# A macaron decoder trunk: two constant loads of the first feed-forward in other chunks, and one more row block turned by VectorE

## The chip, the cores and the metric

One core of one Trainium2 chip runs the whole program. The metric is the device time of one execution in microseconds (us). Three runs of the kernel before took 1083.89, 1084.0 and 1087.99 us; the median is 1084.0 us.

## The reference

The kernel computes a trunk of two layers on 256 positions of width 1024, all in float32. Each layer is

```
x = x + 1/2 * SwiGLU_1(RMSNorm(x))
h = RMSNorm(x);  pool | q | kv | k_rope | gate_logits = h @ W_in
    A = causal pooling mixer with windows 2/4/8/16, a map per group, a scale per channel, projected
    B = latent attention with 8 heads and rotary keys, projected
x = x + (sigmoid(g_A) * A + sigmoid(g_B) * B) @ W_out
x = x + 1/2 * SwiGLU_2(RMSNorm(x))

swiglu(h) = (silu(h @ W_gate) * (h @ W_up)) @ W_down        D_MODEL 1024, D_FF 2816
```

and a last RMSNorm follows. The change lies in the feed-forwards (there are four: two in each of two layers), and in two tables that the mixer of the first layer reads much later: the matrix of the pooling windows, and the bias of the gates.

## The kernel before, in words

**Precision.** Float32 products are made of three TensorE passes: every operand is split into a high part (ScalarE copies it, rounded) and a low part (VectorE subtracts the high part from the value). TensorE then multiplies high by high, high by low and low by high (`passes`, lines 1775 to 1777). So each weight group of 128 x 2048 numbers passes through three buffers: `raw` (loaded by SP), `w_hi` (ScalarE, line 728) and `w_lo` (VectorE, line 1131). There are three slots of each. A slot is loaded again when VectorE has split it.

**A feed-forward.** The 2816 hidden channels are cut into 11 chunks of 256. For a chunk j, TensorE first multiplies the normed input by the chunk's up and gate columns (`up_rows`, two row blocks of 128 positions, 24 matmuls each). ScalarE takes the silu of the gate half (line 818), VectorE multiplies it with the up half (`hidden_rows`, line 1353). The result, 128 x 256 for each row block, has to be transposed before it can be multiplied by the chunk's down weights. For the nine chunks 0 to 8 the down product uses a scheme with seven block products in place of eight (`seven`, in the groups FIRST, SECOND and THIRD): it needs the four transposed tiles as they are (`plainA`), four sums of them (`addA`, `sumA`), the plain down weights (`plainB`) and sums of these (`addB`, `sumB`). Work on chunk j and on the down product of chunk j - 1 alternate on TensorE: up rows 0, FIRST, up rows 1, SECOND, the transposes of chunk j, THIRD.

**How a chunk is transposed.** In the chunks 2 to 9 the second row block is transposed by TensorE (`turn_hidden`, line 1874, two transposes) and copied out of PSUM by ScalarE (`copy_hidden`, line 833). The first row block takes another way: VectorE transposes it in blocks of 32 x 32 (`turn_blocks`, line 1359), SP stores the 128 KB to a buffer in DRAM called `hid_blocks` (`store_hidden`, line 503) and, when the store has landed, issues four loads of 32 KB that bring the blocks back to their places (`fetch_hidden`, line 511). ScalarE's `plainA` and VectorE's `addA` of that chunk wait for all four (the semaphore `hid_moved`). In chunks 0, 1 and 10 TensorE transposes both row blocks (four transposes) and ScalarE makes both copies (lines 830 and 833); in chunk 1 the first of these copies counts `hid_moved` up in place of the four loads.

**Order.** Every engine runs its own list in order; there is no scheduler. On SP the list of a feed-forward is: up weights of chunks 0 and 1, down weights of chunk 0, up weights of chunk 2, down weights of chunk 1 (`load_seven`, line 497), and then for each j from 3: the two halves of chunk j's up weights (lines 484 and 491), the store of chunk j - 1, the down weights of chunk j - 1, the four fetches. On ScalarE a turn of the loop is `plainA`, `plainB` (lines 853, 854), `sumA`, silu of row block 0, `sumB` (line 859), the split of an up group, silu of row block 1, the split of the other up group, the copy of the transposed block. On VectorE it is `addA`, `plainA`, `plainB`, `sumA`, product of row block 0, `turn_blocks`, `addB`, `sumB`, half a split, product of row block 1, the other half, a split.

**GpSimd in the first feed-forward.** It waits until the products of the fourth chunk have been made, and then issues loads from `load_tables` on its own DMA queue: rotary frequencies, positions, the causal mask, the pooling windows (`window`, 768 KB), inverse counts and scales. In `rotary_angles` it makes the angles of the rotary embedding in 27 small steps, and after every third step it waits for one more product of VectorE. The loop over `unit` goes through the same eight steps twice. The function `rest` then begins with two broadcasts of the gate bias, one for each row block (`gates[:, t, :]`, 1 MB written each), released when ScalarE has split the down weights of the last chunks but two and but one; a second layer does the same.

Of the kernel before, what the change touches and what calls it, by code (L numbers as in the profile page):

```python
# [159 lines left out]
def trunk(nc, x_in, positions, gains, ffn1_up, ffn1_down, w_in, b_gate, pool_maps, pool_scale,  # L160
          w_pool_proj, q_latent_norm, w_uq, kv_latent_norm, w_ukv, w_attn_proj, w_out,
          ffn2_up, ffn2_down, c_causal, c_window, c_inv_count, c_rotary, out):
    with ExitStack() as ctx:
# [120 lines left out]
        hid_copied = event("hid_copied", 2 * (SEVEN + 1))  # L284
        hid_turned, hid_stored = event("hid_turned", 2 * (SEVEN - 1)), event("hid_stored", 2 * (SEVEN - 1) * 16)
        hid_moved = event("hid_moved", 2 * SEVEN * MOVED)
# [187 lines left out]
        def _(sp):  # L474
# [25 lines left out]
            def store_hidden(L, f, j):  # L500

                sp.wait_ge(hid_turned.sem, hid_turned.upto(L, f * (SEVEN - 1) + j - 1))
                sp.dma_start(hid_blocks.rearrange("m i r e -> (i r) m e"),
                             silu_sb[:, 0, :].rearrange("p (m e) -> p m e", m=BLOCKS)).then_inc(hid_stored.sem, 16)

            def fetch_hidden(L, f, j):

                sp.wait_ge(hid_stored.sem, hid_stored.upto(L, (f * (SEVEN - 1) + j - 1) * 16))
                for m in range(BLOCKS):
                    dst = hidT[m * BLOCK:(m + 1) * BLOCK, 0, :].rearrange("r (i e) -> r i e", i=BLOCKS)  # L510
                    sp.dma_start(dst, hid_blocks[m].rearrange("i r e -> r i e")).then_inc(hid_moved.sem, 16)
# [13 lines left out]
            def ffn(L, f):  # L525
# [13 lines left out]
                load_up(L, f, q0 + 2, 0, 2, 1)  # L539
                load_seven(L, f, q0 + 2, 1)  # L540
                with nc.sync.Fori(3, NCH) as j:
                    load_up(L, f, q0 + j - 1, 2, j, 0)
# [20 lines left out]
        def _(pool):  # L563
# [10 lines left out]
            def load_tables():  # L574
# [8 lines left out]
                pool.dma_start(causal[:, P:], c_causal).then_inc(const_landed, 16)  # L583
                pool.dma_start(window[:, :], c_window.bitcast(F32R)).then_inc(const_landed, 16)
                broadcast(inv_count[:, :], c_inv_count, const_landed)
# [31 lines left out]
            def rotary_angles():  # L617
# [4 lines left out]
                for t in range(TB):  # L622
                    cols = slice(QUAD + t * HALF, QUAD + (t + 1) * HALF)
                    tensor(angle[:, cols], freq[:, cols], pos_col[:, t:t + 1].to_broadcast([P, HALF]), ALU.mult)

                for unit in (1024.0, 1.0):
                    scalar(turns, angle, 1.0 / (2 * np.pi * unit), ALU.mult, ROUND, ALU.add)
                    scalar(turns, turns, -ROUND, ALU.add)
                    for c in TWO_PI:
                        scalar(product, turns, -c * unit, ALU.mult)  # L630
                        tensor(angle, product, angle, ALU.add)
# [38 lines left out]
            def rest(L):  # L670

                for t in range(TB):
                    pool.wait_ge(plainB_hi.sem, plainB_hi.upto(L, SEVEN - TB + t))
                    broadcast(gates[:, t, :], b_gate[bass.ds(L, 1), :], bias_landed)
# [44 lines left out]
        def _(act):  # L719
# [104 lines left out]
            def copy_hidden(L, f, j):  # L824
# [3 lines left out]
                act.wait_ge(hid_tr.sem, hid_tr.upto(L, f * NCH + j + 1))  # L828
                if isinstance(j, int):
                    first = act.activation(hid_rows[0], tile_rows(psum[:, tr_bank(j), :], 0), ACT.Copy)  # L830
                    if j:
                        first.then_inc(hid_moved.sem, MOVED)
                act.activation(hid_rows[1], tile_rows(psum[:, tr_bank(j), :], 1), ACT.Copy).then_inc(hid_copied.sem, 1)
# [289 lines left out]
        def _(dve):  # L1123
# [338 lines left out]
            def ffn(L, f):  # L1462
# [13 lines left out]
                sumB_half(L, f, 0, 0)  # L1476
                hidden_product(L, f, 1)
                sumB_half(L, f, 0, 1)
# [293 lines left out]
        def _(pe):  # L1772
# [97 lines left out]
            def turn_hidden(L, f, j):  # L1870
                wait(act_done, L, (f * NCH + j) * TB + TB)
                for t in range(TB) if isinstance(j, int) and not 2 <= j < NCH - 1 else (1,):
                    for k in range(KCH):
# [389 lines left out]
```

## Time and profile before

| | |
|---|---|
| median of 3 runs | 1084.0 us |
| profiled execution | 1084.53 us |
| its span, first to last instruction | 1082.8 us |
| TensorE matmul busy | 1072.5 us (99%) |
| VectorE busy | 906.6 us (84%) |
| ScalarE busy | 649.3 us (60%) |
| GpSimd busy | 78.5 us (7%) |
| DMA traffic | 215.78 MB, 199 GB/s over the span |
| chain that ended last, by engine | PE 90%, ACT 3%, DVE 3%, DMA 2%, issue 2% |

The engines are named as in the profile: PE is TensorE, DVE is VectorE, ACT is ScalarE, POOL is GpSimd, SP is the engine that issues most DMAs; SPq and POOLq are the DMA issues of SP and GpSimd. A chain that is TensorE for 90% says that TensorE sets the time nearly everywhere. Matmuls are pipelined, so a row of one matmul shows 0.39 us while the next one starts 0.23 us after it. "Landing" is the time from the issue of a DMA to its semaphore. In the lists of instructions the words in square brackets give how long the engine was idle ahead of the instruction, and what ended the idle time.

### The profile page before, as it was taken

To read this page: it belongs to the slowest core of one execution; us is meant where nothing else is said; L and a number is where in the kernel's file an instruction comes from. 1 tells how busy PE (TensorE), PEld (TensorE's weight loads), DVE (VectorE), ACT (ScalarE), POOL (GpSimd) and SP (SyncE) were. 2 spreads that over 40 slices of the span, in tenths; PEclk is the share of its full clock that TensorE was granted. 3 is DMA by queue.
4 is the path that set the end of the run, shared out by engine and by line. 5 is a ranking of instruction groups with operands and counts; after the bars stand their busy time and mean duration, and the time that the engine had idled before them with its cause. 6 is when DMAs were issued, how large, how long until landed. Compare 5 with 4: busy or idle time off the path is not lost.

```text
span 1082.8 us, 15616 instructions
## 1 busy us (share of the span) xinstructions
PE 1072.5 (99%) x5212; PEld 894.3 (83%) x5212; DVE 906.6 (84%) x1247; ACT 649.3 (60%) x881; POOL 78.5 (7%) x102
## 2 busy tenths in 40 slices
PE   9999999999999999999999999999999999999997
PEld 6887778988988888888888888888899888888886
DVE  6999988766897699999889999986679877999996
ACT  6655655656964565655665655645569446665664
POOL 0034410100200000000000000001002000000000
PEclk9999999999999999999999999999999999999999
DMA  9577695653555557666647668848445555666761
GB/s 297 182 249 234 186 313 189 233 169 124 165 172 180 189 171 236 192 221 222 206 149 227 191 217 279 264 140 277 147 133 167 193 171 161 213 204 209 232 193 75
DMA packets 175420, 215.78 MB, mean 199 GB/s; under 512 B 40536, under 2 KB 138912, under 8 KB 174864
## 3 DMA queue, kind: packets, MB, share of 16 engines
q1 hardware_dynamic: 172928, 205.55, 58.9%
q0 software_dynamic: 2144, 9.12, 2.5%
q8 instruction: 28, 0.46, 0.2%
q10 hardware_dynamic: 304, 0.53, 0.1%
q14 instruction: 16, 0.13, 0.0%
HBM read 209.79 MB, written 5.24 MB: 199 GB/s over the span
## 4 chain that ended last, share of the span: by engine, by line
PE 90%; ACT 3%; DVE 3%; DMA 2%; issue 2%; POOL 0%; SPq 0%; DVEq 0%; ACTq 0%; POOLq 0%
PE psum L1775 28%; PE psum L1777 28%; PE psum L1776 28%; PE psum L1793 2%; PE psum L1874 1%; DMA raw<-ffn_up_dram 1%; DVE w_lo L1131 1%; ACT w_hi L728 1%; ACT xs L930 1%; DMA scores<-hid_blocks 1%; PE psum L1866 1%; DVE xs L1131 0%; PE psum L2092 0%; PE psum L2227 0%; DVE small_T L1131 0%
## 5 line engine op out<-in xcount | busy, mean ns | idle before, releaser
L1131 DVE TENSOR_TENSOR w_lo<-raw,w_hi 128x512 fp32r<-128x512 f32 (+4 forms) x282 | 412.8, 1490 | 76.7 <-ACT w_hi L728 75.4
L1775 PE MATMUL psum<-w_hi,xT 128*128 128x512 f32 (+2 forms) x984 | 383.0, 389 | 0.0
L1777 PE MATMUL psum<-w_hi,xT 128*128 128x512 f32 (+2 forms) x984 | 379.3, 385 | 0.0
L1776 PE MATMUL psum<-w_lo,xT 128*128 128x512 f32 (+2 forms) x984 | 378.8, 385 | 0.0
L728 ACT ACTIVATE w_hi<-raw 128x2048 fp32r<-128x2048 f32 (+5 forms) x166 | 282.6, 1708 | 72.7 <-PE psum L1777 66.9
L1775 PEld LDWEIGHTS psum<-w_hi,xT 128*128 128x128 f32 x984 | 184.7, 188 | 39.5 <-DVE w_lo L1131 1.2
L1777 PEld LDWEIGHTS psum<-w_hi,xT 128*128 128x128 f32 x984 | 184.7, 188 | 37.0
L1776 PEld LDWEIGHTS psum<-w_lo,xT 128*128 128x128 f32 x984 | 184.9, 188 | 34.7 <-issue 0.2
L859 ACT ACTIVATE oT<-xs 128x1024 fp32r<-128x1024 f32 x72 | 76.5, 1062 | 86.0 <-DVE xs L1131 86.0
L818 ACT ACTIVATE scores<-psum,stat 128x256 f32<-128x256 f32 x88 | 40.9, 469 | 86.1 <-PE psum L1777 84.9
L1131 DVE TENSOR_TENSOR oT<-xs,oT 128x1024 fp32r<-128x1024 f32 x72 | 87.8, 1223 | 0.0
L1775 PE MATMUL psum<-w_hi,small_T 128*128 128x512 f32 x172 | 68.3, 397 | 2.4 <-DVE w_lo L1131 2.4
L1777 PE MATMUL psum<-w_hi,small_T 128*128 128x512 f32 x172 | 67.1, 390 | 0.0
L1776 PE MATMUL psum<-w_lo,small_T 128*128 128x512 f32 x172 | 67.0, 390 | 0.0
L1353 DVE SCALAR_TENSOR_TENSOR scores<-psum,stat,scores 128x256 f32<-128x256 f32 x88 | 42.0, 481 | 29.7 <-ACT scores L818 29.4
L1775 PE MATMUL psum<-oT,small_T 128*128 128x512 f32 x144 | 59.4, 413 | 0.0
L1777 PE MATMUL psum<-oT,small_T 128*128 128x512 f32 x144 | 56.5, 392 | 0.0
L1776 PE MATMUL psum<-oT,small_T 128*128 128x512 f32 x144 | 56.2, 390 | 0.0
L842 ACT ACTIVATE small_T<-scores 128x256 fp32r<-128x256 f32 x80 | 29.0, 410 | 42.6 <-PE psum L1777 35.5
L1131 DVE TENSOR_TENSOR xs<-raw,xs 128x512 f32<-128x512 f32 x72 | 50.3, 698 | 2.3
L787 ACT ACTIVATE xT<-psum 128x512 fp32r<-128x512 f32 x28 | 16.8, 599 | 49.8 <-PE psum L1793 49.8
L1131 DVE TENSOR_TENSOR xs<-raw 128x1024 f32<-128x1024 f32 x36 | 42.7, 1187 | 0.0
(238 smaller groups left out, 1406.2 us busy)
## 6 DMA issues: line engine op xcount, KB each, us to landing
raw<-ffn_up_dram SPq DMA_DIRECT2D x170, 512.0 KB, 4.9
raw<-ffn_down_dram SPq DMA_DIRECT2D x44, 1024.0 KB, 5.0
raw<-w_in_dram SPq DMA_DIRECT2D x20, 1024.0 KB, 5.2
raw<-w_attn_proj_dram SPq DMA_DIRECT2D x8, 1024.0 KB, 5.0
raw<-w_out_dram SPq DMA_DIRECT2D x8, 1024.0 KB, 5.0
raw<-w_uq_dram SPq DMA_DIRECT2D x8, 576.0 KB, 4.1
hid_blocks<-scores SPq DMA_DIRECT2D x32, 128.0 KB, 2.0
scores<-hid_blocks SPq DMA_DIRECT2D x128, 32.0 KB, 4.2
```

The source lines that it names most:

```text
L728: last = act.activation(dst(w_hi[:, r, :]), src(raw[:, r, :] if room is None else room), ACT.Copy)
L787: act.activation(dst, src, ACT.Copy).then_inc(done.sem, 1)
L818: act.activation(silu_sb[:, t, :], psum[:, gu_bank(j, t), 0:CH], ACT.Silu, scale=rstd(t)).then_inc(silu_done.sem, 1)
L842: last = act.activation(tile_rows(small_T[:, 0, 0:N512], t), hid_rows[t], ACT.Copy)
L859: act.activation(tsum_hi[:, cols], tsum[:, cols], ACT.Copy).then_inc(sumB_hi.sem, 1)
L930: last = act.activation(rope_rows(p)[1][i * HALF:(i + 1) * HALF], psum[(i ^ 1) * HALF:((i ^ 1) + 1) * HALF, 2 + QRO, 0:S], ACT.Copy)
L1131: return dve.tensor_tensor(dst, a, b, ALU.subtract)
L1353: dve.scalar_tensor_tensor(out=act_sb[:, t, :], in0=psum[:, gu_bank(j, t), CH:2 * CH], scalar=rstd(t), in1=silu_sb[:, t, :], op0=ALU.mult, ...
L1775: nc.tensor.matmul(dst, a_hi, b_hi, start=first, stop=False)
L1776: nc.tensor.matmul(dst, a_hi, b_lo, start=False, stop=False)
L1777: return nc.tensor.matmul(dst, a_lo, b_hi, start=False, stop=last)
L1793: last = nc.tensor.transpose(dst[:, k * P:(k + 1) * P], src[:, k * P:(k + 1) * P], ident[:, :])
```

## The change

It has two parts. In the first feed-forward of the first layer, GpSimd issues the load of `window` after the fifth step of `rotary_angles` and no longer in `load_tables`, and it issues the gate bias of row block 1 at the start of the second turn of the loop over `unit` and no longer in `rest` (the second layer keeps both broadcasts in `rest`). In all four feed-forwards, the first row block of chunk 1 goes the way that chunks 2 to 9 take: VectorE turns it between the products of the two row blocks, SP stores and fetches it after the down weights of chunk 1 and ahead of the up weights of chunk 3; TensorE makes two transposes there in place of four, and ScalarE one copy in place of two.

```diff
--- before.py
+++ after.py
@@ -282,7 +282,7 @@
         hid_hi = event("hid_hi", 2)
         hid_lo = event("hid_lo", 2)
         hid_copied = event("hid_copied", 2 * (SEVEN + 1))
-        hid_turned, hid_stored = event("hid_turned", 2 * (SEVEN - 1)), event("hid_stored", 2 * (SEVEN - 1) * 16)
+        hid_turned, hid_stored = event("hid_turned", 2 * SEVEN), event("hid_stored", 2 * SEVEN * 16)
         hid_moved = event("hid_moved", 2 * SEVEN * MOVED)
         hid_blocks = nc.dram_tensor("hid_blocks", (BLOCKS, BLOCKS, BLOCK, KCH * BLOCK), F32, kind="Internal").ap()
         plainA_hi, plainA_lo = event("plainA_hi", 2 * (SEVEN + 1)), event("plainA_lo", 2 * (SEVEN + 1))
@@ -499,13 +499,13 @@
 
             def store_hidden(L, f, j):
 
-                sp.wait_ge(hid_turned.sem, hid_turned.upto(L, f * (SEVEN - 1) + j - 1))
+                sp.wait_ge(hid_turned.sem, hid_turned.upto(L, f * SEVEN + j))
                 sp.dma_start(hid_blocks.rearrange("m i r e -> (i r) m e"),
                              silu_sb[:, 0, :].rearrange("p (m e) -> p m e", m=BLOCKS)).then_inc(hid_stored.sem, 16)
 
             def fetch_hidden(L, f, j):
 
-                sp.wait_ge(hid_stored.sem, hid_stored.upto(L, (f * (SEVEN - 1) + j - 1) * 16))
+                sp.wait_ge(hid_stored.sem, hid_stored.upto(L, (f * SEVEN + j) * 16))
                 for m in range(BLOCKS):
                     dst = hidT[m * BLOCK:(m + 1) * BLOCK, 0, :].rearrange("r (i e) -> r i e", i=BLOCKS)
                     sp.dma_start(dst, hid_blocks[m].rearrange("i r e -> r i e")).then_inc(hid_moved.sem, 16)
@@ -538,6 +538,8 @@
                 load_up(L, f, q0 + 1, 2, 2, 0)
                 load_up(L, f, q0 + 2, 0, 2, 1)
                 load_seven(L, f, q0 + 2, 1)
+                store_hidden(L, f, 1)
+                fetch_hidden(L, f, 1)
                 with nc.sync.Fori(3, NCH) as j:
                     load_up(L, f, q0 + j - 1, 2, j, 0)
                     load_up(L, f, q0 + j, 0, j, 1)
@@ -581,7 +583,6 @@
                 with nc.allow_non_contiguous_dma(reason="256 positions"):
                     pool.dma_start(pos_col_i[:, :], positions.rearrange("b (t p) -> p (b t)", p=P)).then_inc(pos_landed, 16)
                 pool.dma_start(causal[:, P:], c_causal).then_inc(const_landed, 16)
-                pool.dma_start(window[:, :], c_window.bitcast(F32R)).then_inc(const_landed, 16)
                 broadcast(inv_count[:, :], c_inv_count, const_landed)
                 with nc.allow_non_contiguous_dma(reason="1024 scales"):
                     pool.dma_start(pscale[:, :, :], pool_scale.rearrange("l (g p) -> p l g", p=P)).then_inc(const_landed, 16)
@@ -623,7 +624,10 @@
                     cols = slice(QUAD + t * HALF, QUAD + (t + 1) * HALF)
                     tensor(angle[:, cols], freq[:, cols], pos_col[:, t:t + 1].to_broadcast([P, HALF]), ALU.mult)
 
+                pool.dma_start(window[:, :], c_window.bitcast(F32R)).then_inc(const_landed, 16)
                 for unit in (1024.0, 1.0):
+                    if unit == 1.0:
+                        broadcast(gates[:, 1, :], b_gate[0:1, :], bias_landed)
                     scalar(turns, angle, 1.0 / (2 * np.pi * unit), ALU.mult, ROUND, ALU.add)
                     scalar(turns, turns, -ROUND, ALU.add)
                     for c in TWO_PI:
@@ -670,6 +674,8 @@
             def rest(L):
 
                 for t in range(TB):
+                    if L == 0 and t:
+                        continue
                     pool.wait_ge(plainB_hi.sem, plainB_hi.upto(L, SEVEN - TB + t))
                     broadcast(gates[:, t, :], b_gate[bass.ds(L, 1), :], bias_landed)
                 pool.wait_ge(plainB_hi.sem, plainB_hi.upto(L, SEVEN))
@@ -826,10 +832,8 @@
                 if not (isinstance(j, int) and j == 0):
                     act.wait_ge(plainA_lo.sem, plainA_lo.upto(L, f * (SEVEN + 1) + j))
                 act.wait_ge(hid_tr.sem, hid_tr.upto(L, f * NCH + j + 1))
-                if isinstance(j, int):
-                    first = act.activation(hid_rows[0], tile_rows(psum[:, tr_bank(j), :], 0), ACT.Copy)
-                    if j:
-                        first.then_inc(hid_moved.sem, MOVED)
+                if isinstance(j, int) and j == 0:
+                    act.activation(hid_rows[0], tile_rows(psum[:, tr_bank(j), :], 0), ACT.Copy)
                 act.activation(hid_rows[1], tile_rows(psum[:, tr_bank(j), :], 1), ACT.Copy).then_inc(hid_copied.sem, 1)
 
             def plainA(L, f, d):
@@ -1474,7 +1478,9 @@
                 sumA(L, f, 0)
                 addB_second(L, f, 0)
                 sumB_half(L, f, 0, 0)
-                hidden_product(L, f, 1)
+                hidden_rows(L, f, 1, 0)
+                turn_blocks(L, f, 1)
+                hidden_rows(L, f, 1, 1)
                 sumB_half(L, f, 0, 1)
                 split(L, q0 + 1, 2)
                 split(L, q0 + 2, 0)
@@ -1869,7 +1875,7 @@
 
             def turn_hidden(L, f, j):
                 wait(act_done, L, (f * NCH + j) * TB + TB)
-                for t in range(TB) if isinstance(j, int) and not 2 <= j < NCH - 1 else (1,):
+                for t in range(TB) if isinstance(j, int) and j in (0, NCH - 1) else (1,):
                     for k in range(KCH):
                         last = nc.tensor.transpose(psum[:, tr_bank(j), k * S + t * P:k * S + (t + 1) * P],
                                                    act_sb[:, t, k * P:(k + 1) * P], ident[:, :])
```

## Rows read from the trace of the kernel before

**Rows 1.** The page, busy time of each engine.

```profile
PE 1072.5 (99%) x5212; PEld 894.3 (83%) x5212; DVE 906.6 (84%) x1247; ACT 649.3 (60%) x881; POOL 78.5 (7%) x102
```

**Rows 2.** Timeline of ScalarE, first silu of a chunk: start, duration, instruction, idle before.

```profile
42.49 0.48 ACT L818 ACTIVATE scores<-psum,stat 128x256 f32<-128x256 f32 x1 [1.91 <-PE psum L1777]
...
74.64 0.47 ACT L818 ACTIVATE scores<-psum,stat 128x256 f32<-128x256 f32 x1 [2.31 <-PE psum L1777]
...
107.24 0.48 ACT L818 ACTIVATE scores<-psum,stat 128x256 f32<-128x256 f32 x1 [2.19 <-PE psum L1777]
...
173.88 0.47 ACT L818 ACTIVATE scores<-psum,stat 128x256 f32<-128x256 f32 x1 [2.30 <-PE psum L1777]
...
399.31 0.48 ACT L818 ACTIVATE scores<-psum,stat 128x256 f32<-128x256 f32 x1 [1.93 <-PE psum L1777]
...
527.22 0.47 ACT L818 ACTIVATE scores<-psum,stat 128x256 f32<-128x256 f32 x1 [2.30 <-PE psum L1777]
```

**Rows 3.** Timeline of TensorE: FIRST's first matmul (157.68, 399.18), and a chunk's transposes.

```profile
157.68 0.47 PE L1775 MATMUL psum<-w_hi,small_T 128*128 128x512 f32 x1 [1.99 <-DVE w_lo L1131]
...
391.65 0.60 PE L1874 MATMUL psum<-ident,scores 128*128 128x128 f32 x4
...
399.18 0.50 PE L1775 MATMUL psum<-w_hi,small_T 128*128 128x512 f32 x1
```

**Rows 4.** Timeline of ScalarE, plainA of two chunks.

```profile
153.47 0.73 ACT L842 ACTIVATE small_T<-scores 128x256 fp32r<-128x256 f32 x2 [4.14 <-DMA scores<-hid_blocks]
...
393.84 0.73 ACT L842 ACTIVATE small_T<-scores 128x256 fp32r<-128x256 f32 x2 [0.81 <-PE psum L1777]
```

**Rows 5.** Timeline of GpSimd, the issues that move and the steps around them.

```profile
71.60 0.55 POOL L584 DMA_DIRECT2D window<-c_window_dram  x1
...
81.31 0.29 POOL L612 TENSOR_SCALAR gates<-gates 128x128 f32<-128x128 f32 x1
...
101.17 2.22 POOL L612 TENSOR_SCALAR gates<-gates 128x128 f32<-128x128 f32 x1
...
141.31 1.24 POOL L566 DMA_DIRECT2D gates<-b_gate_dram  x2 [4.83 <-issue]
```

**Rows 6.** DMA issues at 144.03, 71.39, 387.61, 84.3 and 567.38: size, us to landing.

```profile
raw<-ffn_down_dram SPq DMA_DIRECT2D x1, 1024.0 KB, 8.5
...
raw<-ffn_up_dram SPq DMA_DIRECT2D x1, 512.0 KB, 11.3
...
raw<-ffn_down_dram SPq DMA_DIRECT2D x1, 1024.0 KB, 4.9
...
scores<-hid_blocks SPq DMA_DIRECT2D x1, 32.0 KB, 2.5
...
raw<-ffn_down_dram SPq DMA_DIRECT2D x1, 1024.0 KB, 5.5
```

**Rows 7.** By line: all 32 stores (L503), then all 128 fetches (L511).

```profile
DMA to landing us min/median/max: 1.9/2.0/6.7
...
DMA to landing us min/median/max: 1.9/4.2/7.9
```

**Rows 8.** Timeline of SP: a fetch of four, and the second feed-forward's down load.

```profile
82.90 1.76 SPq L511 DMA_DIRECT2D scores<-hid_blocks  x4
...
387.61 0.37 SPq L497 DMA_DIRECT2D raw<-ffn_down_dram  x1
```

**Rows 9.** Timeline of VectorE: the products of chunk 1, and a turn.

```profile
389.01 0.88 DVE L1353 SCALAR_TENSOR_TENSOR scores<-psum,stat,scores 128x256 f32<-128x256 f32 x2 [0.35 <-ACT scores L818]
...
400.34 0.45 DVE L1359 STREAM_TRANSPOSE scores<-scores 128x256 f32<-128x256 f32 x1
```

**Rows 10.** Windows: length, busy us (instructions) of PE, PEld, DVE, ACT, POOL; clock, DMA share, GB/s.

```profile
142.00:146.00 4.00, 4.00 (x20) 3.29 (x19) 3.93 (x5) 3.23 (x3) 0.54 (x1) 1.00 0.92 265
392.00:394.00 2.00, 2.00 (x11) 1.47 (x10) 2.00 (x2) 0.82 (x3) 0.00 (x0) 1.00 0.01 2
```

## The prediction

> **What bounds the kernel now.** I read four views in this order: the busy shares, the start times of the same operation from chunk to chunk, TensorE's own late starts, and then the DMAs behind them. The busy shares [rows 1] say that TensorE is busy for 99% of the span, so an edit can pay only where it shortens TensorE's work or one of its few gaps, and it costs wherever it opens a gap. To find gaps I compared the four feed-forwards. In each, ScalarE's silu of the first row block of a chunk (L818) serves as a marker. From the third chunk to the last one it takes 527.22 - 399.31 = 127.91 us in the second feed-forward, but 173.88 - 42.49 = 131.39 us in the first [rows 2]. The first feed-forward is therefore 3.48 us worse than it could be, and the other three have nothing to win in those chunks.
>
> Where do the 3.48 us sit? The largest piece is one matmul at 157.68, which waited 1.99 us on VectorE [rows 3]; behind VectorE stands ScalarE at 153.47, which had waited 4.14 us for the hidden blocks to come back from DRAM [rows 4]. Those were late because GpSimd had issued two gate-bias broadcasts at 141.31 [rows 5], 1 MB each, and the 1 MB load of down weights at 144.03 took 8.5 us beside them [rows 6] (first row), against 4.9 us for the same load in the second feed-forward [rows 6] (third row). I take 2.1 us for it, the 1.99 us of the row and 0.1 us of restart (the matmul that comes first after a wait is followed a little later than usual). A second piece is between 74.64 and 107.24: 32.60 us for two chunks, against 2 x 127.91 / 8 = 31.98 in the second feed-forward [rows 2], so 0.6 us. GpSimd issued its table loads around 71.60, where the window table stands [rows 5], and the up-weight load issued at 71.39 took 11.3 us [rows 6] (second row). The other 0.8 us are small and not touched by any edit.
>
> **The change, part by part.**
>
> *One bias broadcast less at 141.31: gain 2.1 us.* The edit leaves one 1 MB broadcast there. From 142 to 146 the queues moved 265 GB/s x 4 us = 1.06 MB [rows 10] (first row), so one broadcast alone is through by 146, while the down load, whose bytes start about 1 us after its issue at 144.03 (an estimate: half of what a lone store takes [rows 7]), would be held up by at most 1 us, and the fetch behind it as much. How late may a fetch be? The down load came 8.5 - 4.9 = 3.6 us late and ScalarE with it, so on time it would have started at 149.9; TensorE lost 2.1 us of the 3.6, so 1.5 us are covered, and 1 us fits. If the delay is only halved, to 1.8 us, 0.3 us of the stall stay. Bounds: 1.5 to 2.2 us.
>
> *The moved bias broadcast: 0.* It is issued when GpSimd's second round of angle steps begins, ahead of the operation at 101.17 [rows 5]. It then runs beside up-weight loads only; one of those has to be 11.3 us long before it tells, and then by 0.6 us for two chunks, as at 71.39. GpSimd's own steps behind it move by one issue, 0.6 us, and are gated by the products anyway. Bounds 0 to 0.3 us of loss.
>
> *The window table, from 71.60 to about 81.3: gain 0.5 us.* 768 KB leave the place where the 11.3 us load stood; a part of its 6 us of excess over the 4.9 us of a load alone [rows 6] (third row) would do, since all its excess cost 0.6 us. What is late next there is the store of the hidden blocks, 6.7 us at its longest [rows 7]; it is queued behind that load and gains with it. In the new place, ahead of the operation at 81.31 [rows 5], the table runs beside the tail of a down load and a fetch, which have 1.5 us of cover. Bounds: 0.7 us of gain to 0.5 us of loss.
>
> *Two transposes less on TensorE, one copy less on ScalarE: 0.* Four transposes take 0.60 us [rows 3] (second row), two of them at most 0.3 us, so in four feed-forwards at most 1.2 us. I book none of it, because TensorE will wait a few microseconds later for something that does not move with it; it is worth up to 1.2 us only if that wait stays away.
>
> *The second chunk's first row block through DRAM: loss 5.8 us.* This is the edit that matters. Before, TensorE transposed both blocks and ScalarE copied them, and ScalarE began to use them at 393.84 [rows 4]. Now VectorE turns the first one, SP stores it (128 KB) and then, after the store has landed, issues four fetches; both ScalarE (plain operands, and the weight pieces queued behind them) and VectorE (the sums) wait for all four. Step by step in the second feed-forward:
> - VectorE's first product starts at 389.01 [rows 9] (first row). In an ordinary chunk a turn takes 0.45 us [rows 9] (second row), and it starts 0.52 us after the product ahead of it, which takes about 0.48 us, so it ends at 389.98, and SP stores at 390.0. SP is free: it issued the down load at 387.61 [rows 8].
> - A store takes 2.0 us in the median, 1.9 at best and 6.7 behind a stretched load [rows 7] (first row). Here it is queued behind that down load, which lands at 387.61 + 4.9 = 392.5 [rows 6, 8], so I give it 392.8; left alone it would land at 392.0.
> - Four fetches take SP 1.76 us to issue [rows 8], the last one starting 1.4 us after the first, at 394.2. A fetch takes 1.9 to 7.9 us, 4.2 in the median [rows 7] (second row), but the median stands behind a down load issued just before; at 84.3, with that load nearly done, the last took 2.5 us [rows 6] (fourth row). Here the queues are empty, share 0.01 from 392 to 394 [rows 10] (second row). I take 2.1 us: landed at 396.3.
> - From ScalarE's first read of the fetched blocks to TensorE's matmul is 157.68 - 153.47 = 4.21 us when all wait for them [rows 3, 4]: TensorE starts at 400.5 instead of 399.18 [rows 3] (third row), 1.3 us late.
>
> The same offsets hold in each feed-forward (product to down load issue, 1.4 us), except that in the third one the down load takes 5.5 us [rows 6] (fifth row), 0.6 us more. Sum: 4 x 1.3 + 0.6 = 5.8 us. Bounds: with a lone store and the best fetch, 390.0 + 2.0 + 0.05 + 1.4 + 1.9 + 4.2 = 399.6, a loss of 0.4 us. VectorE's extra 0.5 us for the turn costs about as much by itself, because the weight piece that it splits next is what TensorE waits for after that, but the two don't add: the fetch is the later one. With a store landed at 392.9 and a fetch of 2.5 us: 392.95 + 1.4 + 2.5 + 4.2 = 401.1, a loss of 1.9 us. So 1.6 to 7.6 us in all.
>
> The Trainium skill ("DMA: Bandwidth & Descriptors", section "Anatomy of one DMA — SWDGE (gpsimd) path") gives about 2.0 us fixed plus the bytes over 436 GB/s for each DMA. By that rule the store would take 2.3 us and a fetch 2.1 us, TensorE would be 0.9 us late, and the sum of this part 3.5 us; the trace's own stores behind a load are longer than that rule, which counts no queue.
>
> *Sum.* 5.8 - 2.1 - 0.5 = +3.2 us. The profiled execution took 1084.53 us (span 1082.8), so it would become 1087.7; the median of the runs is 0.5 us lower, and for it I say 1087.2 us.
>
> **The rivals.**
> 1. *The round trip is nearly hidden.* The store overtakes the tail of the down load and the fetches take 1.9 us: 0.4 us per feed-forward, 1.6 us in all, and the full gains, 2.2 and 0.7 us: 1084.0 - 1.3 = 1082.7 us. For it: there is no traffic after 392. Against it: the stores that follow a load end after it.
> 2. *Clearly slower.* The fetches take the ordinary 4 us also here: landed at 394.2 + 4.0 = 398.2, TensorE at 402.4, 3.2 us per feed-forward, 12.8 us in all, less 2.6: 1094.2 us. It decides once the last fetch lands after 397.0 (8.0 us in four feed-forwards, 5.4 us net). For it: the median of 4.2 us. Against it: nothing is queued ahead of these fetches.
> 3. *The moved window table hits its new place.* It is issued beside a fetch, on another queue; if it takes half the rate, down load and fetch land 2.2 us late, 0.7 us past their cover, and the 0.5 us gain is lost as well: 1087.2 + 1.1 = 1088.3 us. The Trainium skill (same page, section "Queues, rings and completion order") says that a DMA engine alternates between its queues packet by packet, so a load of GpSimd does not stand behind those of SP but shares with them; the 8.5 us load agrees.
> 4. *All helps and nothing waits.* The 3.48 us of the first feed-forward and the 1.2 us of transposes: 1084.0 - 4.7 = 1079.3 us. That is the most the rows can give, and it needs a round trip shorter than any row shows.
>
> **How the numbers follow.** Forecast 0.50, rival 1 0.22, rival 2 0.13, rival 3 0.12, rival 4 0.03. A measurement of this kernel tells 0.5%, 5.4 us, from no change: below 1078.6 is faster, above 1089.4 slower. Faster: even rival 4 stays inside, so 0.03. Slower: rival 2, and the upper ends of the forecast and of rival 3 (7.6 - 2 = +5.6): 0.20. Within: 0.77. The range takes in rival 1 and rival 3 with their spread and leaves out rival 2: 1082.3 to 1091.0.
>
> **What would show it.** TensorE's first matmul on the turned rows of the second chunk starts some 11.5 us after VectorE's first product of that chunk (10.17 us now), idle about 1.3 us, released by VectorE behind ScalarE behind the fetch; ScalarE's wait there names the hidden blocks. The store takes 2.8 us, each fetch about 2. In the first feed-forward the idle of 1.99 us at the ninth chunk is gone, and the load of 11.3 us is below 8. The prediction is wrong if ScalarE's wait at the second chunk still ends with TensorE, if the fetches take 4 us, or if the stall of the ninth chunk stays.

## The result, and the profile after

The changed kernel took 1087.61 us (median of 20 runs, 1086.88 to 1089.81) against 1084.49 us for the kernel before in the same series (20 runs, 1083.56 to 1088.29). The ratio is 1.0026, with a 95% interval of 1.0019 to 1.0034: slower by some 3 us, and inside the 0.5% that I had set as the bound of no change. The profiled execution took 1087.26 us, with a span of 1085.5 us against 1082.8 us.

The page of the changed kernel, busy time of each engine, answers to [rows 1]. It shows that TensorE works no longer than before, so the added time is idle time:

```profile
PE 1072.4 (99%) x5204; PEld 894.1 (82%) x5204; DVE 908.8 (84%) x1251; ACT 647.9 (60%) x877; POOL 78.2 (7%) x102
```

Eight transposes of TensorE and four copies of ScalarE are gone, four turns of VectorE have come. The second chunk of the second feed-forward, where the prediction was worked out, reads as follows. VectorE's timeline (start, duration, instruction, idle before; answers to [rows 9]):

```profile
388.69 0.48 DVE L1357 SCALAR_TENSOR_TENSOR scores<-psum,stat,scores 128x256 f32<-128x256 f32 x1 [0.35 <-ACT scores L824]
389.20 0.45 DVE L1363 STREAM_TRANSPOSE scores<-scores 128x256 f32<-128x256 f32 x1
389.57 0.44 DVE L1357 SCALAR_TENSOR_TENSOR scores<-psum,stat,scores 128x256 f32<-128x256 f32 x1
389.94 1.21 DVE L1135 TENSOR_TENSOR oT<-xs,oT 128x1024 fp32r<-128x1024 f32 x1
391.30 2.29 DVE L1135 TENSOR_TENSOR w_lo<-raw,w_hi 128x2048 fp32r<-128x2048 f32 x1 [0.15 <-DVE oT L1135]
...
397.94 1.83 DVE L1135 TENSOR_TENSOR w_lo<-raw,w_hi 128x512 fp32r<-128x512 f32 x2 [0.33 <-ACT w_hi L858]
```

SP's timeline, then the landing of the store issued at 389.68 and of the last fetch at 393.9 (size, us to landing; answers to [rows 6 to 8]):

```profile
387.29 0.37 SPq L497 DMA_DIRECT2D raw<-ffn_down_dram  x1
389.68 0.37 SPq L503 DMA_DIRECT2D hid_blocks<-scores  x1
392.54 1.75 SPq L511 DMA_DIRECT2D scores<-hid_blocks  x4
...
hid_blocks<-scores SPq DMA_DIRECT2D x1, 128.0 KB, 2.8
...
scores<-hid_blocks SPq DMA_DIRECT2D x1, 32.0 KB, 1.8
```

And ScalarE's first read of the fetched blocks, and TensorE's two waits (answers to [rows 3, 4]):

```profile
395.71 0.72 ACT L846 ACTIVATE small_T<-scores 128x256 fp32r<-128x256 f32 x2 [3.52 <-DMA scores<-hid_blocks]
...
393.64 0.50 PE L1781 MATMUL psum<-w_hi,xT 128*128 128x512 f32 x1 [0.54 <-DVE w_lo L1135]
...
399.82 0.50 PE L1781 MATMUL psum<-w_hi,small_T 128*128 128x512 f32 x1 [0.45 <-DVE w_lo L1135]
```

The turn is issued, stored, fetched and waited for as the steps of the prediction say: ScalarE now waits for the hidden blocks (3.52 us, where it waited 0.81 us for TensorE), and TensorE is idle twice, 0.54 us at the up rows of the third chunk and 0.45 us at the seven products. The second of these waits goes back to the fetch: VectorE's split at 397.94, which TensorE waits for, had itself waited 0.33 us for ScalarE's `plainB`, and that follows the read of the fetched blocks.

The markers of [rows 2], the silu of each chunk, say how much each stretch lost. I give the shift of the changed kernel's marker against the one of before, at the edges of each stretch (my subtraction):

| stretch (times of before) | shift at its start and end, us | change, us |
|---|---|---|
| up to the first silu | 0 to 0.46 | +0.46 |
| second chunk, first feed-forward | 0.46 to 1.45 | +0.99 |
| 74.64 to 107.24 (the window table's old place) | 1.45 to 1.05 | -0.40 |
| 139.76 to 164.76 (the bias broadcasts) | 1.06 to -0.34 | -1.40 |
| second chunk, second feed-forward | -0.33 to 0.62 | +0.95 |
| second chunk, third feed-forward | 0.50 to 1.48 | +0.98 |
| second chunk, fourth feed-forward | 1.53 to 2.64 | +1.11 |

The four second chunks make +4.03 us, the two stretches in the first feed-forward -1.80 us. With the 0.46 us at the start that is +2.7 us, the difference of the spans. The first silu came between 17.3 and 18.4 us in the profiles of the eleven other kernels, with every kind of edit, so I take those 0.46 us for the scatter of the start.

The stall of the ninth chunk is smaller but still there. TensorE's timeline of the changed kernel, and the down load issued beside the one broadcast that is left:

```profile
157.33 0.47 PE L1781 MATMUL psum<-w_hi,small_T 128*128 128x512 f32 x1 [0.57 <-DVE w_lo L1135]
```

```profile
raw<-ffn_down_dram SPq DMA_DIRECT2D x1, 1024.0 KB, 7.2
```

### The profile page after: what moved, and what is told of

It is laid out like the page before. It is cut to its first block, busy times and chain, and to the rows that moved or that the text cites. A ratio compares the mean times of both kernels' runs of the same rounds, so it can differ in the third digit from the quotient of the medians.

```text
span 1085.5 us, 15620 instructions
## 1 busy us (share of the span) xinstructions
PE 1072.4 (99%) x5204; PEld 894.1 (82%) x5204; DVE 908.8 (84%) x1251; ACT 647.9 (60%) x877; POOL 78.2 (7%) x102
## 4 chain that ended last, share of the span: by engine, by line
PE 87%; ACT 4%; DVE 3%; DMA 2%; issue 2%; SPq 1%; POOL 0%; ACTq 0%; DVEq 0%; POOLq 0%
PE psum L1781 28%; PE psum L1783 27%; PE psum L1782 27%; PE psum L1799 2%; DMA scores<-hid_blocks 1%; DVE w_lo L1135 1%; DMA hid_blocks<-scores 1%; PE psum L1880 1%; ACT w_hi L734 1%; ACT xs L934 1%; PE psum L1872 1%; SPq L511 1%; DVE xs L1135 0%; ACT w_hi L858 0%; PE psum L2098 0%
```

## The experiments

Ten kernels were run in three series, and each series had its own runs of the kernel before, whose median was 1083.97, 1085.0 and 1084.64 us. The first four kernels share one series, the next three another, the last three a third. The changed kernel was in none of them, so where a kernel is compared with it, the ratios to before are compared. The theory: two parts that add, a loss at the second chunks made of VectorE's turn (0.45 us each) and the round trip through DRAM (the rest), and a gain from one broadcast less.

**e1: GpSimd's part alone.** The changed kernel with everything about the second chunk put back.

```diff
-                hidden_rows(L, f, 1, 0)
-                turn_blocks(L, f, 1)
-                hidden_rows(L, f, 1, 1)
+                hidden_product(L, f, 1)
...
-                store_hidden(L, f, 1)
-                fetch_hidden(L, f, 1)
```

> Only GpSimd's two loads are moved; the second chunk is turned as before. Theory (two parts that add): the silu marker of the first feed-forward came back 1.8 us in the profile of the change (0.4 us near the old place of the window table, 1.4 us near the bias broadcasts), so this kernel is 1.8 us faster than before, ratio 0.9983, and its second chunks look as before. Rival (the parts are coupled, since the moved loads meet shifted chunks only when the second chunk is later): a gain below 1 us. Both leave the 0.57 us of TensorE idle in the ninth chunk of the first feed-forward.

Measured: 1082.42 us against 1083.97 us, ratio 0.9985 (0.9976 to 0.9994). From before the first chunks to the end its profile gained 2.3 us (shift 0.78 to -1.56), all of it in the first feed-forward, 2.2 us of it at the broadcasts, where TensorE had no wait at all. The gain is there without the second chunk's edit, as the theory says. The interval (0.65 to 2.6 us) does not exclude the rival's "below 1 us"; that is left to the markers and to e7, e8 and e10. The missing 0.57 us of idle was foretold by neither side, and e10 takes it up. And one wait is new. TensorE, in the chunk behind the window table's new place (issued at 82.25):

```profile
91.72 0.47 PE L1779 MATMUL psum<-w_hi,small_T 128*128 128x512 f32 x1 [0.42 <-DVE w_lo L1135]
```

**e2: the second chunk's row block alone.** The kernel before with that part of the diff.

> Only the second chunk's first row block goes through DRAM; GpSimd's loads stand as before. Theory: each feed-forward loses 0.94 to 1.1 us, 4.0 us in all, ratio 1.0037; in each, TensorE is idle twice, 0.54 us and about 0.5 us. Rival: the 0.46 us by which the profile of the change was late already ahead of its first chunk belong to the change, then 4.5 us and a first silu 0.46 us later than before.

Measured: 1087.39 us, ratio 1.0031 (1.0020 to 1.0042). The second chunks lost 0.86, 0.95, 1.03 and 0.83 us, 3.7 us in all, with the same two waits in each (0.54 to 0.73 us, then 0.29 to 0.50 us). Its first silu is at 17.82, 0.21 us later than before, so the rival about the start falls. Its profile has something more: after TensorE's 1.85 us of idle in the ninth chunk, the granted clock went down. Windows of e2 (length; busy us and count of PE, PEld, DVE, ACT, POOL; granted clock; DMA share; GB/s):

```profile
158.00:160.00 2.00, 2.00 (x8) 1.64 (x8) 1.97 (x4) 0.00 (x0) 0.01 (x1) 0.81 0.95 262
160.00:162.00 2.00, 2.00 (x6) 1.52 (x6) 1.93 (x4) 1.30 (x2) 0.00 (x0) 0.50 0.78 231
162.00:164.00 2.00, 2.00 (x9) 1.60 (x8) 2.00 (x2) 0.99 (x2) 0.00 (x0) 0.83 0.51 72
```

The same windows of the kernel before, which had been idle for 1.99 us at the same matmul, show no fall:

```profile
158.00:160.00 2.00, 2.00 (x10) 1.67 (x9) 1.97 (x4) 0.00 (x0) 0.00 (x0) 1.00 1.00 339
160.00:162.00 2.00, 2.00 (x10) 1.65 (x9) 1.93 (x4) 1.47 (x2) 0.00 (x0) 1.00 0.57 176
```

In e2 the engine ran at its lower level, 1.2 GHz, for some 3 us, six matmuls in 2 us in place of ten, and lost 1.7 us by it between the markers at 156 and 164. The profiled execution took 1089.09 us, 1.7 us over the median of its kernel, so I take the fall for a property of this execution and not of the edit. In e3, idle for 1.83 us at the same matmul, the clock stayed at 1.00.

**e3: the turn alone.** The kernel before with a VectorE turn between the two products of the second chunk, whose result nobody uses.

```diff
-                hidden_product(L, f, 1)
+                hidden_rows(L, f, 1, 0)
+                turn_blocks(L, f, 1)
+                hidden_rows(L, f, 1, 1)
```

> The kernel before with one more VectorE turn of 0.45 us between the two products of the second chunk, whose result nobody uses; transposes, copies, stores and fetches as before. It prices VectorE's share. Theory: VectorE has no slack there (the matmul at 393.52 waited for its split), so TensorE starts 0.4 to 0.5 us later after the seven products, 1.6 to 2.0 us in all, ratio 1.0017, and there is one idle of about 0.3 us and not two. Rival: the cover is real, the turn costs under 0.5 us in all, and the whole loss is the round trip.

Measured: 1085.51 us, ratio 1.0013 (1.0004 to 1.0022), which is 1.4 us. By the markers each second chunk lost 0.41, 0.43, 0.45 and 0.47 us, 1.8 us in all. TensorE's timeline in the second feed-forward: one wait, and none at the seven products.

```profile
394.12 0.50 PE L1777 MATMUL psum<-w_hi,xT 128*128 128x512 f32 x1 [0.32 <-DVE w_lo L1131]
...
399.78 0.50 PE L1777 MATMUL psum<-w_hi,small_T 128*128 128x512 f32 x1
```

So the turn has no cover: its 0.45 us reach TensorE whole. The row also prices the two transposes saved. With them saved the same wait is 0.54 us, without them 0.32 us, so the saving of 0.22 us has become idle time. In the next wait, at the seven products, it can't show either, since that one goes back to the fetch.

**e4: a small down load ahead of the store.** The changed kernel; of the down weights of the second chunk a quarter of the columns is loaded, the rest of that operand is left out.

```diff
+                n = D // 4 if isinstance(j, int) else D
-                sp.dma_start(raw[:, 1, :].rearrange("p (k n) -> p k n", k=KCH),
+                sp.dma_start(raw[:, 1, :].rearrange("p (k n) -> p k n", k=KCH)[:, :, 0:n],
```

> The changed kernel with a quarter of the down weights of the second chunk loaded (256 KB in place of 1 MB; the rest of that operand is left out, the work on it is done). Theory (the store stands behind the down load in SP's queue): the store lands 2.0 us after its issue and not 2.8, the fetches are 0.8 us earlier, the second idle of TensorE (0.45 to 0.6 us) goes and the first (0.54 us) stays: about 2 us faster than the changed kernel, 1085.6. Rival (a store to DRAM takes 2.8 us there whatever is ahead of it): store 2.8 us, 1087.6.

Measured: 1084.08 us, ratio to before 1.0000 (0.9991 to 1.0010). That is 1.5 us better than the 1085.6 us expected; 0.5 us of it is the level of the series (1083.97 us for the kernel before, against 1084.49 us where the changed kernel was measured). The landings of the down load and of the store in the second feed-forward:

```profile
raw<-ffn_down_dram SPq DMA_DIRECT2D x1, 256.0 KB, 2.6
...
hid_blocks<-scores SPq DMA_DIRECT2D x1, 128.0 KB, 2.0
```

and TensorE there, whose next wait of that chunk, at the seven products, is gone:

```profile
392.33 0.50 PE L1782 MATMUL psum<-w_hi,xT 128*128 128x512 f32 x1 [0.55 <-DVE w_lo L1136]
```

The store lands after 2.0 us in place of 2.8 us, so what is ahead of it in SP's queue does hold it up. (Whether it waits for its turn, or shares the DMA engines with the load until 392.1, the run does not tell apart.) The fetches took 1.7 to 2.0 us in the median of four, much as in the changed kernel (1.7 to 1.9 us). The second chunks now lose 0.40, 0.43, 0.47 and 0.46 us, just the 1.8 us of e3. The round trip is thus hidden as soon as it is 0.8 us shorter, and the turn stays. With the 1.4 us that the first feed-forward gained here at the broadcasts, this makes the ratio of 1.0000.

**e6: two queues for the fetches.** The changed kernel, where ScalarE issues two of the second chunk's four fetches.

```diff
+                fetch_half(L, f, 1)    # ScalarE, ahead of plainA: waits for the store, issues m = 2, 3
...
-                for m in range(BLOCKS):
+                for m in range(BLOCKS // 2 if isinstance(j, int) else BLOCKS):
```

> The changed kernel, but of the second chunk's four fetches ScalarE issues two, on its own queue, while it is idle. Theory (the four issues in a row, 1.4 us from the first to the last, are part of the round trip): the last fetch is issued 0.9 us earlier, ScalarE starts plainA some 0.8 us earlier, the second idle of TensorE goes, and VectorE's share stays: 0.5 us per feed-forward, 1085.6 us, 2 us faster than the changed kernel. Rival (the fetches share the DMA engines and are bound by those, or the queue of ScalarE is slower to start): no gain, 1087.6.

Measured: 1086.27 us against 1085.0 us, ratio 1.0012 (1.0003 to 1.0021), where the changed kernel had 1.0026; that is 1.5 us better where 2 us were expected, and the two intervals overlap a little. The second chunks lost 0.44, 0.42, 0.55 and 0.88 us, 2.3 us in place of 4.0 us. ScalarE's timeline in the second feed-forward:

```profile
391.99 0.84 ACTq L853 DMA_DIRECT2D scores<-hid_blocks  x2
394.46 0.72 ACT L846 ACTIVATE small_T<-scores 128x256 fp32r<-128x256 f32 x2 [2.79 <-DMA scores<-hid_blocks]
```

plainA starts 2.47 us after the first of these issues; in the changed kernel it was 3.17 us after the first of SP's four. SP's two issues run beside ScalarE's two now; of the 0.9 us expected from this, 0.7 us came. As in e1, there is a wait behind the new place of the window table, 0.30 us at 91.5. In the fourth feed-forward a part of the second wait, 0.36 us, was still there.

**e7: the broadcast of row block 0 one chunk later.** e1 with one count raised.

```diff
-                    pool.wait_ge(plainB_hi.sem, plainB_hi.upto(L, SEVEN - TB + t))
+                    pool.wait_ge(plainB_hi.sem, plainB_hi.upto(L, SEVEN - TB + (t if L else 1)))
```

> GpSimd's part alone, and in the first layer the bias broadcast of row block 0 is released one chunk later than now, by the split of the down weights, as in the second layer, where a 1 MB broadcast at that point of a chunk cost nothing. Theory: the last 0.57 us of idle in the ninth chunk go (0.7 us with the restart), so 0.7 us better than GpSimd's part alone: 1.8 + 0.7 = 2.5 us faster than before, ratio 0.9977. Rival: the broadcast then meets the loads of the lat_gain and gain rows and the last down loads, and the gain is lost again there: as GpSimd's part alone, or worse.

Measured: 1082.92 us, ratio 0.9981 (0.9972 to 0.9990), and the edit did nothing. GpSimd's timeline has the broadcast 1.54 us after the marker, as in e1:

```profile
140.52 0.64 POOL L566 DMA_DIRECT2D gates<-b_gate_dram  x1 [4.85 <-DVE scores L1357]
```

What releases it is the last of the angle steps, which waits for a product of the same chunk; the split that I had moved it to was over by then. The theory was not tested, and the run serves as a second one of e1. TensorE had no wait in the ninth chunk here either.

**e8: the bias alone.** e1 with the window table loaded in its old place.

> Of GpSimd's part only the moved bias broadcast; the window table is loaded where it was. Theory: of the 1.8 us, 1.4 us are the broadcast's and 0.4 us the table's: 1.4 us faster than before, ratio 0.9987, with the 11.3 us up load back. Rival: the table's place also shifts the phase of GpSimd's steps, and takes all or none of the gain with it.

Measured: 1083.12 us, ratio 0.9983 (0.9974 to 0.9992), no worse than e1. The shift between 139.76 and 164.76 is -1.47 us, as expected. But between 74.64 and 107.24 it is -0.42 us here as well, though the table stands where it stood. So it is in e2 (-0.41) and e3 (-0.38), which have nothing moved on GpSimd, and in the changed kernel (-0.40). The up load of 11.3 us [rows 6] was 10.9 us here, 10.7 us in e3 and 8.7 us in the changed kernel, whose row is:

```profile
raw<-ffn_up_dram SPq DMA_DIRECT2D x1, 512.0 KB, 8.7
```

Two microseconds of that load, the move of the table gives back, and TensorE gains nothing by them. The 0.4 us were bad luck of the one profile of before. In nine of the other eleven profiles this stretch was 0.37 to 0.43 us shorter, wherever the table stood; only in e1 (-0.06) and e6 (-0.15) was it not, and these are the two with a wait behind the table's new place.

**e9: the broadcast twelve microseconds later.** e1, and the first layer's broadcast waits for the last split.

```diff
-                    pool.wait_ge(plainB_hi.sem, plainB_hi.upto(L, SEVEN - TB + t))
+                    pool.wait_ge(plainB_hi.sem, plainB_hi.upto(L, SEVEN - TB + (t if L else TB)))
```

> GpSimd's part alone, with the broadcast of row block 0's bias in the first layer held until the last down weights of the scheme with seven products are split (one chunk later than e7, whose edit moved nothing: its condition was already met when the angle steps ended, so it was issued at 140.5 as before). Theory: the chunk at 140 then has no broadcast beside it, the down load takes 5 us and TensorE has no idle there in any run: as e1 or 0.6 us better, 1081.9 us. Rival: the broadcast lands in the next chunk together with the latent gains and the gain row (0.8 MB) and makes a stall of its own there.

Measured: 1081.98 us against 1084.64 us, ratio 0.9971 (0.9960 to 0.9982), the fastest of all these kernels: faster than before, and 0.6 us faster by the medians than e10, the same kernel without this edit, in the same series (the intervals overlap). GpSimd's broadcast, ScalarE's plainA in the chunk at 140, and the down load there:

```profile
152.71 0.64 POOL L566 DMA_DIRECT2D gates<-b_gate_dram  x1 [16.73 <-ACT w_hi L858]
```

```profile
149.92 0.73 ACT L846 ACTIVATE small_T<-scores 128x256 fp32r<-128x256 f32 x2 [1.08 <-PE psum L1781]
```

```profile
raw<-ffn_down_dram SPq DMA_DIRECT2D x1, 1024.0 KB, 5.0
```

ScalarE waits for TensorE again and not for the fetch, and TensorE has no wait there. In the next chunk a store and a down load took 6.7 us each beside 1.8 MB of GpSimd's, but the marker shift did not move (-2.67 to -2.66), so the rival stall did not open.

**e10: GpSimd's part once more.**

> GpSimd's part alone once more, for a second profile. In the ninth chunk of the first feed-forward TensorE was idle 0.57 us in the change, 0.54 and 0.55 us in two experiments with the same broadcast, but not at all in e1. Theory (the stall varies from one execution to the next, the broadcast and the down load meet by chance): it may come back here, and the times agree with those of e1, ratio 0.9985 within 0.0009. Rival (without the second chunk's turn it is gone for good): none again, and the down load below 6.7 us.

Measured: 1082.61 us, ratio 0.9981 (0.9972 to 0.9990). The stall is back, in the same program that had none in e1. TensorE, and the down load (5.8 us in e1, 6.7 us in e7):

```profile
155.88 0.47 PE L1779 MATMUL psum<-w_hi,small_T 128*128 128x512 f32 x1 [0.83 <-DVE w_lo L1135]
```

```profile
raw<-ffn_down_dram SPq DMA_DIRECT2D x1, 1024.0 KB, 7.4
```

So with one broadcast beside it the down load takes from 5.8 to 7.4 us, differing from one execution to the next of the same program, and TensorE is idle 0 to 0.83 us. The seven profiles with this broadcast fall in line: no wait where the load took 5.8 (e1) and 6.7 us (e7); 0.54, 0.55, 0.57, 0.67 and 0.83 us where it took 7.0 (e8), 7.1 (e4), 7.2 (the changed kernel), 7.3 (e6) and 7.4 us (e10).

**e11: half of row block 0's bias early.**

> GpSimd's part alone, and half of the bias of row block 0 (the 1024 columns that the angles do not use, 0.5 MB) is broadcast at 102 beside that of row block 1; only the other 0.5 MB stay at 140. Theory: 1.5 MB beside the up loads at 102 cost nothing, since these have some 5 us of cover, and the stall of the ninth chunk is gone in every run: 0.6 us better than the change's GpSimd part where that shows one, 1081.9 us. Rival: the up loads at 102 to 104 land 4 us later and a new stall of 0.3 us or more opens in the seventh chunk.

Measured: 1082.48 us, ratio 0.9975 (0.9965 to 0.9986). With 0.5 MB at 141.6 the down load took 6.0 us and TensorE had no wait. At 102 the up loads took 9.3, 8.9 and 9.9 us, and the wait at 123.89 was 0.36 us where other kernels have 0.23 us. Both sides are right in small: no stall in the ninth chunk (but e1 and e7 had none either), 0.1 us added elsewhere. Against e10, run in the same series, the interval doesn't tell it apart.

## Why the prediction was right

**The sign and the size.** Forecast +3.2 us, measured +3.1 us in the medians. That is closer than the steps deserve, and in part luck. Three terms were off: the round trip by 1.8 us too much loss, the bias by 0.7 us and the window table by 0.5 us too much gain. The errors cancel down to 0.6 us, and the terms as measured by the markers, 4.0 - 1.4, make +2.6 us; the other 0.5 us to the +3.1 us of the medians are not accounted for.

**The round trip, 5.8 us expected, 4.0 us measured.** The mechanism is the one foretold, and e2, e3 and e4 show it: the store behind the down load (2.8 us as foretold, 2.0 us when that load is small), four fetches in a row, then ScalarE, VectorE, TensorE. The sizes that were off: a fetch took 1.8 us where I took 2.1 us, and 4.11 us passed from ScalarE to TensorE and not 4.21 us. The store was issued where expected, so TensorE started 11.13 us after VectorE's first product (399.82 - 388.69), against 11.5 us forecast and 10.17 us before. The 0.6 us more for the third feed-forward were wrong: the down load of 5.5 us [rows 6] was 4.8 us in the changed kernel, so I had read the scatter of one execution as a property of the place.

**What the loss is made of.** The prediction said that the turn costs some 0.5 us by itself, that the trip costs more, and that the two don't add, since the fetch is the later one. The runs agree. By e3 the turn costs 0.45 us in each feed-forward with no round trip at all; with the trip it is 1.0 us. TensorE then starts 4.11 us after ScalarE's first read of the fetched blocks, as where all wait for a fetch [rows 3, 4], and VectorE stood idle for ScalarE before its last split. When the trip is 0.8 us shorter (e4), the turn's 0.45 us are all that is left. What the prediction had otherwise is the shape of the idle time: it named one wait of 1.3 us behind the fetch, and there are two, first 0.54 us for the split that the turn delays, and then 0.45 us for the fetch. A trip without VectorE's turn ahead of the split was not run.

**Two transposes less: 0, right.** e3 against the changed kernel shows the 0.22 us turn into idle time.

**One broadcast less: 2.1 us expected, 1.4 us measured in the changed kernel.** The step that failed is "one broadcast alone is through by 146", and with it "held up by at most 1 us". The down load took 7.2 us, 2.3 us over its time alone. The 265 GB/s from 142 to 146 [rows 10] were moved with two broadcasts under way. The DMA view of that stretch, GpSimd's queue in the kernel before and in the changed kernel (packets, MB, share of the DMA engines):

```profile
q0 software_dynamic: 113, 0.93, 76.6%
...
q0 software_dynamic: 23, 0.19, 53.4%
```

The changed kernel is 1.05 us later there, but in its stretch from 143 to 147 it is still only 0.56 MB. The one broadcast (issued at 142.36) was through at about 148.4 and not at 146, and in the first 2.3 us after the issue of the down load at 145.09 SP's queue moved nothing at all; in e9, with no broadcast there, it moved 0.26 MB in the same 2.3 us. The cover of 1.5 us was nearly right: the seven profiles under e10 put it at 1.6 to 1.8 us. In e1, e7, e8 and e10, which have the same broadcast there, the load took between 5.8 and 7.4 us and the markers gained 1.15 to 2.21 us, so the term varies with the execution. The lower bound of 1.5 us was a little too high.

**The moved broadcast: 0, right.** No wait shows in the changed kernel's chunks around 102.

**The window table: 0.5 us expected, nothing measured.** e2, e3 and e8 have the same 0.4 us without the move, and the load of 11.3 us fell to 8.7 us without any gain. The step that failed was the comparison of one stretch of one profile with the second feed-forward: a difference of 0.6 us over two chunks is within what one execution differs from the next there.

**The rivals.** Rival 1 had the right direction for the trip's size, but no store overtook the down load. The fetches of rival 2 did not take 4 us, because the queues were empty, as the row of windows had said. The window table of rival 3 took 4.9 us in its new place (issued 82.96) beside a fetch of 3.2 us; no wait of TensorE followed in the changed kernel, nor in five other profiles with the table there. But in two, e1 and e6, ScalarE waited up to 2.58 us for the fetched blocks and TensorE then 0.42 and 0.30 us, so rival 3's mechanism exists and opens in some executions. (Its sum has a slip: 0.7 us and the lost 0.5 us are 1.2 us, and its time 1088.4 us.) Rival 4 needed a trip that costs nothing, and it cost 1.0 us in each feed-forward.

**The signs.** Of those that the prediction set itself, the wait on the hidden blocks, the store of 2.8 us and the fetches of about 2 us came true. Two did not: the 11.3 us load became 8.7 us and not less than 8, and the stall of the ninth chunk is not gone, 0.57 us of its 1.99 us stay. By the prediction's own last sentence that counts against its second part, the broadcast.

**Open.** Why the down load beside one broadcast takes 5.8 us in one execution and 7.4 us in another is not known. The traces show only that the broadcast starts at a different pace: 3 us after its issue 0.39 MB had been moved in e1, and 0.14 to 0.35 MB in the six others; but among these six the one with the slower start does not always have the later landing. Nor is it known why the sum of the parts by their medians, -1.6 us (e1) and +3.4 us (e2), is 1.3 us short of the +3.1 us of the whole; the intervals of e1 and e2, about 1 us to each side, allow for it.

## What to carry to other kernels

A short operation that is moved to an engine with slack on average can still cost its whole length: look at what is queued behind it at that place, and at who waits for it, as VectorE's split was waited for here. A round trip of two DMAs costs its issue times and its place in the queue on top of twice its landing time; before it replaces work of a busy engine, count from the last producer to the first reader, and compare this with the idle time in the row of that reader. Move a large load of another queue to a chunk where no small transfer has a reader close behind it, and check what releases it: in e7 another condition did, and the edit was empty. A rate that was measured with two transfers under way does not say how long one of them takes alone. And a stall read from a single profile is worth a second profile before it is booked.

## What the runs showed of the hardware

A fetch of 32 KB in empty queues took 1.6 to 2.0 us in the four second chunks of the changed kernel, where the best of 128 before was 1.9 us [rows 7].

A 128 KB store issued 2.4 us behind a 1 MB load on the same queue landed after 2.8 to 2.9 us in the changed kernel, and after 1.9 to 2.0 us in e4, where that load was 256 KB.

A 1 MB load that SP issues while a broadcast of GpSimd is under way starts late: in the changed kernel it had moved nothing 2.3 us after its issue, in e9 without the broadcast 0.26 MB. It landed after 7.2 us and 5.0 us.

Three profiles have a wait of nearly the same length at the same matmul: 1.85 us in e2, 1.83 us in e3, 1.99 us in the kernel before. The granted clock went down to 0.50 after the first and stayed at 1.00 after the other two. A wait of this size can thus cost 1.7 us more than its length, and it did so in one of three.
